# Last rows of a final RMSNorm: four rows to ScalarE and Pool, two between the last adds, one store on another queue

### What does this kernel compute?

```python
def rmsnorm(x, g):
    xf = x.astype(jnp.float32)
    y = xf * lax.rsqrt(jnp.mean(xf * xf, axis=-1, keepdims=True) + RMS_EPS)
    return (y * g.astype(jnp.float32)).astype(x.dtype)
...
    return y @ w_out + b_out, new_buf      # end of odd_layer
...
        x = x + out
    return rmsnorm(x, final_norm_g), ...   # end of trunk
```

### Which lines change?

Rows 8 to 11 are no longer scaled by VectorE. Behind each of their statistics ScalarE multiplies the row by 1/rms (`Copy` with a scale per partition), and Pool then multiplies it by the weight; SyncE's store of these rows waits for Pool. VectorE scales row 12 after the fourth add of block 3 and row 13 after the sixth; row 14 follows the last add, and then row 15 in halves as before. The second half of row 15 is stored from ScalarE's DMA queue, the first still from SyncE's.

```diff
@@ sp_C
-        for n in range(2):
-            sp.wait_ge(S("dve_fin"), 16 + n)
-            sp.dma_start(out=rows(D["y"], 3, 3)[:, 512 * n:512 * (n + 1)], in_=xo[15][:, 512 * n:512 * (n + 1)]).then_inc(S("out_last"), 16)
+        sp.wait_ge(S("dve_fin"), 12)
+        sp.dma_start(out=rows(D["y"], 3, 3)[:, 0:512], in_=xo[15][:, 0:512]).then_inc(S("out_last"), 16)
@@ sp_out
-        sp.wait_ge(S("dve_fin"), q + 1)
+        if b == 2:
+            sp.wait_ge(S("pool_row"), q - 7 + 8)
+        else:
+            sp.wait_ge(S("dve_fin"), q + 1 if q < 8 else q - 3)
@@ pool_C
+        for q in range(8, 12):
+            pool.wait_ge(S("act_xs"), q - 7)
+            pool.tensor_tensor(out=xo[q], in0=xo[q], in1=fgbc, op=ALU.mult).then_inc(S("pool_row"), 1)
@@ act_C
         for i in range(4):
             act_sq(8 + i)
             act_fin(2 + i, 8 + i, 9 + i)
+            act.wait_ge(S("act_r2"), 3 + i)
+            act.activation(out=xo[8 + i], in_=xo[8 + i], func=AF.Copy, scale=rstd2[:, 8 + i:9 + i]).then_inc(S("act_xs"), 1)
...
+        act.wait_ge(S("dve_fin"), 13)
+        act.dma_start(out=rows(D["y"], 3, 3)[:, 512:1024], in_=xo[15][:, 512:1024]).then_inc(S("out_last"), 16)
@@ dve_C
-            if i % 2:
-                dve_fin(8 + i // 2)
-        for i in range(3):
-            dve_fin(12 + i)
+            if i in (3, 5):
+                dve_fin(12 + (i - 3) // 2)
+        dve_fin(14)
```

### Where does the old version spend its time?

One profiled execution on the slowest core, in us unless ns is written; L12 is line 12 of the kernel. 1 busy time (PEld: TensorE's weight loads), 2 busy tenths in 40 slices (PEclk: granted clock), 3 DMA queues, 4 the chain that ended last, 5 costly groups with the idle time before them and its releaser, 6 DMA issues.

```text
span 949.9 us, 17372 instructions; the slowest of 8 cores (939.4 to 949.9 us)
## 1 busy us (share of the span) xinstructions
PE 874.2 (92%) x5447; PEld 463.4 (49%) x5447; DVE 502.0 (53%) x949; ACT 457.9 (48%) x941; POOL 266.4 (28%) x253
## 2 busy tenths in 40 slices
PE   1899999999969799999999999977999999999995
PEld 1555555555534344444444454433655566554442
DVE  3677665565535454555444343432434554357886
ACT  4555222222225656666555656652243334675573
POOL 3000000000021233333311111332566667644530
PEclk9999999999979999999999999998999999999998
DMA  9992299600026555555443222299276987844295
GB/s 234 236 179 45 39 166 171 114 1 1 2 92 129 160 143 160 159 156 158 147 107 68 67 68 68 73 174 210 89 207 139 223 203 180 214 133 128 65 341 218
DMA packets 98470, 129.84 MB, mean 137 GB/s; under 512 B 39615, under 2 KB 73935, under 8 KB 97325
## 3 DMA queue, kind: packets, MB, share of 16 engines
q1 hardware_dynamic: 84093, 83.89, 31.0%
q0 software_dynamic: 14288, 44.83, 24.3%
HBM read 109.42 MB, written 40.57 MB: 158 GB/s over the span
## 4 chain that ended last, share of the span: by engine, by line
PE 63%; DMA 13%; ACT 8%; DVE 6%; issue 6%; POOL 1%; SPq 1%; DVEq 0%; ACTq 0%; POOLq 0%
PE ps L721 19%; PE ps L1009 12%; PE ps L780 9%; DMA glas<-sb_s0r 8%; PE ps L1056 5%; PE ps L1024 4%; PE ps L859 4%; PE ps L851 4%; PE ps L1080 2%; DMA sb_hT<-sb_xn 2%; DMA sb_rr<-x 2%; ACT sb_rr L1159 2%; POOL sb_s0r L581 1%; DVE sb_cc L1799 1%; DMA sb_s0r<-sgla 1%
## 5 line engine op out<-in xcount | busy, mean ns | idle before, releaser
L721 PE MATMUL ps<-sb_hT,sb_Wsc 128*128 128x416 bf16 (+1 forms) x1280 | 226.4, 340 | 1.2 <-DVE sb_hT L1483 1.2
L780 PE MATMUL ps<-sb_rr,sb_hT 128*128 128x512 bf16 x768 | 177.0, 383 | 7.2 <-ACT sb_sghr L1250 6.7
L721 PEld LDWEIGHTS ps<-sb_hT,sb_Wsc 128*128 128x128 bf16 x1280 | 125.7, 98 | 100.6 <-issue 4.3
L1009 PE MATMUL ps<-sb_hT,sb_rr 128*128 128x416 bf16 (+1 forms) x640 | 115.6, 343 | 5.5 <-DVE sb_cc L1748 5.5
L780 PEld LDWEIGHTS ps<-sb_rr,sb_hT 128*128 128x128 bf16 x768 | 74.2, 99 | 95.0 <-issue 17.3
L581 POOL DMA_DIRECT2D sb_s0r<-sgla x32 | 23.0, 719 | 258.0 <-DVE sb_yT L1522 140.8
L665 POOL TENSOR_TENSOR sb_cc<-sb_cc 128x640 bf16<-128x640 f32 x64 | 79.8, 1278 | 51.4 <-PE ps L1024 51.2
L1009 PEld LDWEIGHTS ps<-sb_hT,sb_rr 128*128 128x128 bf16 x640 | 62.9, 99 | 56.5 <-issue 8.8
L1748 DVE SCALAR_TENSOR_TENSOR sb_cc<-ps,sb_smalls,sb_cc 128x416 bf16<-128x416 f32 (+1 forms) x40 | 37.9, 949 | 63.5 <-ACT sb_cc L1395 63.5
L1395 ACT ACTIVATE sb_cc<-ps,sb_smalls 128x416 f32<-128x416 f32 (+1 forms) x40 | 24.1, 605 | 80.6 <-PE ps L1009 80.6
L851 PE MATMUL ps<-sb_Wob,sb_yT 128*128 128x512 bf16 x256 | 61.7, 384 | 0.0
(11 more groups left out here) (256 smaller groups left out, 1330.2 us busy)
## 6 DMA issues: line engine op xcount, KB each, us to landing
sb_rr<-x SPq DMA_DIRECT2D x16, 512.0 KB, 17.3
sb_xt<-x SPq DMA_DIRECT2D x16, 512.0 KB, 4.6
sb_s0r<-sgla POOLq DMA_DIRECT2D x32, 256.0 KB, 4.0
glas<-sb_s0r POOLq DMA_DIRECT2D x32, 256.0 KB, 3.8
x1d<-sb_xt SPq DMA_DIRECT2D x16, 512.0 KB, 3.2
yd<-sb_cc SPq DMA_DIRECT2D x64, 128.0 KB, 7.2
sb_cc<-yd SPq DMA_DIRECT2D x32, 256.0 KB, 4.0
sb_Wsc<-w_sc POOLq DMA_DIRECT2D x7, 1024.0 KB, 30.4
```

The lines of the kernel that those rows point to most:

```text
L721: mm = pe.matmul(bk(key)[:, :n], Wsc[c % 5][:, g, kc, :], hT[:, kc, 416 * b:416 * b + n], start=(kc == 0), stop=(kc == 7))
L780: mm = pe.matmul(bk((nm, t))[:nt(t), :], hT[:, kc, col0(t):col0(t) + nt(t)], WG[nm][:, kc, :], start=(kc == 0), stop=(kc == 7))
L1009: mm = pe.matmul(bk(key)[:, :n], Wab[c][:, kc, g, :], hT[:, kc, 416 * b:416 * b + n], start=(kc == 0), stop=(kc == 7))
```

### How long did it take before?

| what | value |
|---|---|
| times of three runs | 949.15, 976.84 (median), 1024.32 us |
| profiled execution, its own time | 950.95 us |
| its span, slowest core (all cores 939.4 to 949.9) | 949.9 us |
| TensorE busy | 874.2 us (92%) |
| VectorE busy | 502.0 us (53%) |
| ScalarE busy | 457.9 us (48%) |
| Pool busy | 266.4 us (28%) |

### What happened to the run time?

The kernel needs nearly the same time, 0.49% less.

The changed kernel takes 945.89 us beside 950.87 us for the kernel before, each the median of 15 runs. Some runs, two of the three shown above among them, fell in a slower state of the chip, and the ratio, 0.9951 with an interval of 0.994 to 0.9962, leaves these out. It stands for about 4.7 us less. The profiled execution took 944.34 us (950.95 before).

What follows compares the result with a forecast made beforehand. The prediction took VectorE to set the end once TensorE's last projection is done: 3.1 us from its shorter chain and about 1 us from the stores, some 4 us together, gave 946 us, range 941 to 968.

Steps and rivals of the forecast that it cites:

- VectorE sets the end: After the last projection: VectorE's scalings bound the end; it ends near 942.2 in place of 945.3, 3.1 us less.
- The term for the stores: At the kernel's end: rows 8 to 13 stored earlier, last half not queued behind the first on SyncE, about 1 us less.
- ScalarE and Pool off the path: Rows 8 to 11: added ScalarE copies (about 1.06 us) and Pool multiplications (2.36 us a row) lie beside the path.
- The strongest way to be slower: Last block: late ScalarE and VectorE make TensorE wait for banks, row 15's statistic comes ten microseconds later; about 957 us.

### Why was the prediction right in its time and wrong in what sets the end?

The forecast was 946 us, about 4 us less; the changed kernel took 945.89, some 4.7 us less. What it held to set the end was wrong all the same.

**The main cause.** The kernel gained 4.7 us (ratio 0.9951, interval 0.994 to 0.9962) because the stores of rows 11 to 13, and four small stores of another output (`ys`, 16 KB each) queued behind row 11, are issued before the last residual add is done, so that two row stores and not five are issued behind it. VectorE's shorter chain is needed for the gain, but does not bring it by itself. With the changed kernel's short VectorE chain kept and only row 11's store, and what queues behind it, held until row 14 was scaled, the time was 0.9995 of the kernel before (0.9984 to 1.0007): nothing was left of the gain. The tail, from the last projection matmul to the end, went from 6.51 back to 10.79 us; it was 11.48 in the kernel before. By the parts of the change: with rows 8 to 11 moved to ScalarE and Pool, but rows 12 and 13 still scaled behind the last add, the tail was 8.80; scaling these two between the last adds brought it to 6.51; the second DMA queue brought nothing.

**The step that failed: behind TensorE's last projection "VectorE sets the end", so that 3.1 us leave the path as VectorE ends earlier.** VectorE did end 3.1 us earlier (6.90 to 3.81 us after the last matmul), as summed. But it was not what ended last. In the kernel before, two things had to finish: VectorE with one store behind it, at 9.19 us (measured with the stores of rows 12 to 14 left out), and all the stores, at 11.48 us. Of the 2.29 us between them, 1.36 were four small `ys` stores whose issues kept SyncE's queue for 2.1 us between rows 11 and 12 (with them moved ahead of row 11 in the kernel before, the tail was 10.12 us), and 0.93 the bytes of rows 12 to 14. Both had to shrink: VectorE's shorter chain (with the second queue), with the stores held back, gave 0.69 us of tail; the stores alone could give no more than 2.29; the change does both and gives 4.97. That the sum by VectorE came out close is luck in part: VectorE scaled a row every 1.20 us and the stores drained at 1.32 us a row, so counting VectorE's rows gave nearly what counting the stores gives. That link between the two sums is argued, not shown by a run.

**The term for the stores, "about 1 us less", was too small and partly for a wrong reason.** From VectorE's end to the end of the span the time fell by 1.89 us, from 4.59 to 2.70. The prediction put part of it on storing the last half row from ScalarE's queue, a second one. With that half back on SyncE the tail was 6.56 us in place of 6.51, so the second queue gave nothing: SyncE issued the first half in 0.33 us and was free before VectorE ended. The Trainium skill, "DMA: Bandwidth & Descriptors", section "Issuing engines are not separate DMA queues", says that starting DMAs from several engines saves only the time of the issue, as all run on the same DMA engines. The two tails agree.

**ScalarE and Pool off the path: right, but not free.** The prediction put the added work beside the path. ScalarE's copy of a row took 1.15 us (1.06 predicted); Pool's multiplication took 2.36 us for row 11, as predicted, and 2.79 to 3.12 us for rows 8 to 10, with waits for VectorE; both engines had caught up before the last add. VectorE's scalings of rows 6, 7 and 12 beside Pool took 2.18, 2.17 and 1.76 us in place of 1.28, as was foreseen; row 5, also named, did not stretch. The prediction held that the four scalings taken from VectorE would pay for it before the last adds, and so put this term at nothing. They did so for the adds of the last block, but rows 6 and 7 come before those, and the late add behind row 6 kept a PSUM bank from TensorE for 0.21 us. In all, the last ten projection outputs took 17.93 us in place of 17.56; no run shows what the rest of these 0.37 us is. The tail's 4.97 us less these 0.37 are 4.6, and 0.49% of 950.87 us, the measured gain, is 4.7.

**The strongest way to be slower**, in which ScalarE and VectorE fall behind and the last row's statistic comes ten microseconds late, did not come: ScalarE had row 15's statistic 2.30 us after the last matmul, and 2.29 before.

### What carries over to other kernels?

At the end of a kernel, put the bytes that still have to be stored beside the compute that is left: 512 KB took 1.32 us here, so a compute tail that makes a row every 1.20 us only feeds a backlog. Read the DMA rate up to the last microsecond, and the issuing queue in program order, since small stores between late ones delay all that follow (1.36 us here). The chain of waits shows none of this: it ended on VectorE 4.6 us before the end in the kernel before, and 7 us before it with the stores held back. A second issuing queue brought nothing here, where the first took 0.33 us for a store and was free when the data were ready; what it would bring where the first is still issuing, no run shows.

### What did the runs show of the hardware?

The time to issue a store depends on what is in flight. In the kernel before, a 256 KB half took 1.14 to 1.16 us of SyncE's queue behind the stores of rows 12 to 14, which had not all landed; with these three stores left out it took 0.35 us, and in the changed kernel 0.33.

VectorE's scaling and Pool's multiplication of a row take turns rather than share. The timeline of the changed kernel, VectorE's scalings of rows 5, 6 and 7 and then Pool's rows 8 and 9 (start us, duration us; a scaling alone takes 1.28 us, and one beside Pool took 2.24 in the kernel before):

```profile
918.83 1.28 DVE L1840 SCALAR_TENSOR_TENSOR sb_rr<-sb_rr,sb_rstd 128x1024 f32<-128x1024 f32 x1
...
921.22 2.18 DVE L1840 SCALAR_TENSOR_TENSOR sb_rr<-sb_rr,sb_rstd 128x1024 f32<-128x1024 f32 x1
...
924.52 2.17 DVE L1840 SCALAR_TENSOR_TENSOR sb_rr<-sb_rr,sb_rstd 128x1024 f32<-128x1024 f32 x1
```

```profile
919.53 2.79 POOL L699 TENSOR_TENSOR sb_hT<-sb_hT,sb_rr 128x1024 f32<-128x1024 f32 x1 [4.68 <-ACT sb_hT L1458]
922.49 3.12 POOL L699 TENSOR_TENSOR sb_hT<-sb_hT,sb_rr 128x1024 f32<-128x1024 f32 x1 [0.17 <-ACT sb_hT L1458]
```

Pool's row 8 ends at 922.32, and VectorE's row 6 at 923.40, 1.08 us later; Pool's row 9 ends at 925.61, and VectorE's row 7 at 926.69, again 1.08 us later. In the other order, Pool's rows 8 and 9 both end 2.21 us after the VectorE scaling that they met, at 920.11 and 923.40. So each seems to have waited until the other was done and then run nearly its whole length (Pool's row 11, which met no scaling at its start, took 2.36 us). The Trainium skill, "SBUF — State Buffer", section "Who interferes with whom", says that a VectorE instruction with two SBUF inputs contends with a GpSimd instruction that reads SBUF, and its summary for kernel authors that the second one to issue blocks until the first finishes; these four pairs agree. VectorE's adds, which read one input from PSUM, did not stretch: two took 1.28 us at 920.02, while Pool's row 8 ran, and 1.28 us in the kernel before, while Pool was idle.
